# Last stage of a streaming encoder layer: where the pre-norm factor is multiplied in, in what order the last weight chunks are used, and which engine adds the residual

## What was changed

The pre-norm is no longer applied to the activations. ScalarE multiplies the residual stream with the norm's gain, block by block, straight into the high part, VectorE makes the low part of each block, and the products begin; the squares are taken meanwhile, GpSimd folds the 8 squared blocks into 2, TensorE sums those ahead of the fourth gate/up product group into bank 7, and VectorE multiplies each gate sum and each up sum with the reciprocal root (144 columns each, 44 operations more). The gate and up groups of the first chunk are done in halves of the contraction. The last chunk of w_out and of w_down goes output block by output block. VectorE adds both halves of both residuals, GpSimd none. The filling products are fewer (38 and 32 become 22, 30 becomes 20), and some weight splits stand at another place in ScalarE's and VectorE's order. What only declares semaphores is left out.

```diff
@@ -2232,6 +2232,12 @@
 DVE_SHARE = CHUNK * 5 // 8
 TAIL_BANKS = 8
 
+PRE_BANK = 7
+
+PRE_SUMS_AT = 3
+
+FOLDED = ((slice(0, 2), slice(2, 4)), (slice(4, 6), slice(6, 8)), (slice(0, 2), slice(4, 6)))
+
 GAINED_FIRST = 3
 
 
...
-        mix_norm, pre_norm, end_norm = [ColumnNorm(k, n, squares, s["ones"], bank[:, 0, 0:OWN_COLS], f) for n, f in (("mix", 1.0), ("pre", 1.0), ("end", 0.5))]
+        mix_norm, pre_norm, end_norm = [ColumnNorm(k, n, squares, s["ones"], bank[:, b, 0:OWN_COLS], f) for n, b, f in (("mix", 0, 1.0), ("pre", PRE_BANK, 1.0), ("end", 0, 0.5))]
         gain_of = [gains[:, n * KD:n * KD + KD] for n in range(3)]
         HALVES = slice(0, KH), slice(KH, KD)
 
@@ -2364,14 +2371,29 @@
                     return pe.matmul(dst[:, 0:OWN_COLS], lo, moving[:, 0:OWN_COLS], start=False, stop=last)
 
                 def rows_of_weights(c, moving, total, first, finish):
-                    for i in range(CHUNK_ROWS):
+                    closing = first + CHUNK_ROWS == total
+                    for i, n in [(i, n) for n in range(KD) for i in range(CHUNK_ROWS)] if closing else [(i, n) for i in range(CHUNK_ROWS) for n in range(KD)]:
                         m = first + i
-                        for n in range(KD):
-                            at = slice(i * D + n * P, i * D + n * P + P)
-                            last = product(bank[:, n, :], w_hi[c % SPLIT_RING][:, at], w_lo[c % SPLIT_RING][:, at], moving[:, m, :], m == 0, m == total - 1)
-                            if m == total - 1:
-                                last.then_inc(finish, 1)
+                        at = slice(i * D + n * P, i * D + n * P + P)
+                        last = product(bank[:, n, :], w_hi[c % SPLIT_RING][:, at], w_lo[c % SPLIT_RING][:, at], moving[:, m, :], m == 0, m == total - 1)
+                        if m == total - 1:
+                            last.then_inc(finish, 1)
                     return last
+
+                def gate_up_part(c, g, u, some):
+                    for kk in some:
+                        if c == GU_AT and g == 0:
+                            pe.wait_ge(x_lo, kk + 1)
+                        at = slice((2 * kk + g) * P, (2 * kk + g + 1) * P)
+                        last = product(bank[:, u % TAIL_BANKS, :], w_hi[c % SPLIT_RING][:, at], w_lo[c % SPLIT_RING][:, at], x2[:, kk, :], kk == 0, kk == KD - 1)
+                        if kk == KD - 1:
+                            last.then_inc(made, 1)
+
+                def pre_sums():
+                    pe.wait_ge(pooled, len(FOLDED))
+                    for n in range(2):
+                        last = pe.matmul(pre_norm.total, s["ones"], squares[:, n, :], start=n == 0, stop=n == 1)
+                    last.then_inc(pre_norm.summed, 1)
 
                 for c in range(OUT_CHUNKS):
                     weights_there(c)
@@ -2381,24 +2403,25 @@
                 pe.wait_ge(resT_ok, 1)
                 mix_norm.sums(pe)
 
-                pe.wait_ge(resT_ok, 2)
-                keep_clock(pe, bank[:, 1, 0:M2], oT[:, 0, 0:P], oT[:, 0, :], 38)
-                pre_norm.sums(pe, tuple(range(KH, KD)) + tuple(range(KH)))
-                keep_clock(pe, bank[:, 1, 0:M2], oT[:, 0, 0:P], oT[:, 0, :], 32)
-                for f in range(FC):
+                pe.wait_ge(resT_ok, KD)
+                keep_clock(pe, bank[:, 1, 0:M2], oT[:, 0, 0:P], oT[:, 0, :], 22)
+                weights_there(GU_AT)
+                for some in (range(KH), range(KH, KD)):
+                    for g in range(2):
+                        gate_up_part(GU_AT, g, g, some)
+                for f in range(1, FC):
                     c = GU_AT + f
                     weights_there(c)
                     for g in range(2):
                         u = 2 * f + g
+                        if u == PRE_SUMS_AT:
+                            pre_sums()
+                        if u == PRE_BANK:
+                            pe.wait_ge(pre_norm.root_ok, 1)
                         if u >= TAIL_BANKS:
                             v = u - TAIL_BANKS
                             pe.wait_ge((gate_ok, up_ok)[v % 2], v // 2 + 1)
-                        for kk in range(KD):
-                            if u == 0 and kk % KH == 0:
-                                pe.wait_ge(x_lo, kk // KH + 1)
-                            at = slice((2 * kk + g) * P, (2 * kk + g + 1) * P)
-                            last = product(bank[:, u % TAIL_BANKS, :], w_hi[c % SPLIT_RING][:, at], w_lo[c % SPLIT_RING][:, at], x2[:, kk, :], kk == 0, kk == KD - 1)
-                        last.then_inc(made, 1)
+                        gate_up_part(c, g, u, range(KD))
                 pe.wait_ge(up_ok, FC)
                 for c in range(DOWN_AT, CHUNKS):
                     weights_there(c)
@@ -2411,7 +2434,7 @@
                 end_norm.sums(pe)
 
                 pe.wait_ge(downT_ok, 2)
-                keep_clock(pe, bank[:, 1, 0:M2], oT[:, 0, 0:P], oT[:, 0, :], 30)
+                keep_clock(pe, bank[:, 1, 0:M2], oT[:, 0, 0:P], oT[:, 0, :], 20)
                 for h in range(2):
                     pe.wait_ge(yT_ok[h], 1)
                     for i in range(2):
@@ -2438,18 +2461,18 @@
                     if n == GAINED_FIRST:
                         mix_norm.act_root(act)
                     mix_norm.gain(act, n, normed, resT, gain_of[0])
-                for h in (1, 0):
+                for h in range(2):
                     act.wait_ge(h2_ok[h], 1)
+                    for n in range(KH * h, KH * h + KH):
+                        act.activation(x2[:, n, 0:OWN_COLS], hT[:, n, :], ACT.Copy, scale=gain_of[1][:, n:n + 1]).then_inc(x_hi, 1)
                     pre_norm.square(act, HALVES[h], hT)
-                pre_norm.act_root(act)
-                for h in range(2):
-                    act.wait_ge(x_ok, h + 1)
-                    act.activation(x2[:, HALVES[h], 0:OWN_COLS], normed[:, HALVES[h], :], ACT.Copy).then_inc(x_hi, 1)
                 for c in range(GU_AT + EARLY, GU_AT + SPLIT_RING):
                     split_high(c)
+                    if c == GU_AT + EARLY:
+                        pre_norm.act_root(act)
                 for f in range(FC + 1):
                     if f < FC:
-                        act.wait_ge(gate_ok, f + 1)
+                        act.wait_ge(gate_normed, f + 1)
                         act.activation(gate_sum[f % 2][:, :], gate_sum[f % 2][:, :], ACT.Silu).then_inc(silu_ok, 1)
                     if f:
                         act.wait_ge(prod_ok, f)
@@ -2481,41 +2504,47 @@
                         dve.wait_ge(flag, n + 1)
                         dve.tensor_reduce(resT[:, n, :], both(n), axis=AX.X, op=ALU.add).then_inc(ready, 1)
 
-                def residual(norm, flag, sums, dst):
-
-                    norm.invert(dve)
-                    for h in range(2):
-                        dve.wait_ge(norm.gained, KH * (h + 1))
-                        norm.scale(dve, normed[:, HALVES[h], :], flag)
-                    dve.wait_ge(flag, 2)
-                    dve.tensor_tensor(dst[:, HALVES[1], :], hT[:, HALVES[1], :], normed[:, HALVES[1], :], ALU.add).then_inc(sums[1], 1)
+                def residual(norm, flag, h, sums, dst):
+
+                    dve.wait_ge(norm.gained, KH * (h + 1))
+                    norm.scale(dve, normed[:, HALVES[h], :], flag)
+                    dve.wait_ge(flag, h + 1)
+                    dve.tensor_tensor(dst[:, HALVES[h], :], hT[:, HALVES[h], :], normed[:, HALVES[h], :], ALU.add).then_inc(sums[h], 1)
+
+                def x_low(h):
+                    for n in range(KH * h, KH * h + KH):
+                        dve.wait_ge(x_hi, n + 1)
+                        dve.scalar_tensor_tensor(x2[:, n, OWN_COLS:M2], hT[:, n, :], gain_of[1][:, n:n + 1], plain(x2[:, n, 0:OWN_COLS]), ALU.mult, ALU.subtract).then_inc(x_lo, 1)
 
                 for norm in (mix_norm, pre_norm, end_norm):
                     norm.start(dve)
                 for c in range(1, GU_AT + EARLY - 1):
                     split_low(c)
                 take_sums(out_made, resT_ok)
-                residual(mix_norm, mixed, h2_ok, hT)
-                for n, h in enumerate((1, 0)):
-                    dve.wait_ge(h2_ok[h], 1)
-                    dve.tensor_tensor(normed[:, HALVES[h], :], hT[:, HALVES[h], :], gain_of[1][:, HALVES[h]].unsqueeze(2).broadcast_to([P, KH, OWN_COLS]), ALU.mult).then_inc(x_gained, 1)
                 split_low(GU_AT + EARLY - 1)
+                mix_norm.invert(dve)
+                residual(mix_norm, mixed, 0, h2_ok, hT)
+                dve.wait_ge(mix_norm.gained, KD)
+                mix_norm.scale(dve, normed[:, HALVES[1], :], mixed)
+                x_low(0)
+                dve.wait_ge(mixed, 2)
+                dve.tensor_tensor(hT[:, HALVES[1], :], hT[:, HALVES[1], :], normed[:, HALVES[1], :], ALU.add).then_inc(h2_ok[1], 1)
+                x_low(1)
+                split_low(GU_AT + EARLY)
                 pre_norm.invert(dve)
```

(34 more changed lines are left out.)

## The program it belongs to

```python
def _rmsnorm(x, g):
    y = x * lax.rsqrt(jnp.mean(x * x, axis=-1, keepdims=True) + EPS)
    return y * g

def _swiglu(x, w_gu, w_down):
    gate, up = jnp.split(x @ w_gu, 2, axis=-1)
    return (jax.nn.silu(gate) * up) @ w_down

mix = concat(o_mla, o_fox) @ w_out                 # 1024 x 1024
h = h + _rmsnorm(mix, g_mix_post)
y = h + 0.5 * _rmsnorm(_swiglu(_rmsnorm(h, g_ffn2_pre), w_ffn2_gu, w_ffn2_down), g_ffn2_post)   # D_FF = 2816
```

## The kernel as it stood

| what | value |
|---|---|
| time before, median of 2 | 1233.77 us (1232.4 to 1235.13) |
| the profiled execution's own time, its slowest core's span | 1234.81 us, 1233.0 us |
| the other cores' spans | 1217.9 to 1232.5 us |
| TensorE, VectorE, ScalarE, GpSimd busy over the span | 95%, 65%, 45%, 39% |
| 1060 to 1072 us (end of w_out): PE busy, granted clock | 12.00 us, 0.81 |
| 1072 to 1088 us (the chain of norms): PE, DVE busy, clock | 15.85, 12.09 us, 0.81 |
| 1088 to 1105 us (first gate and up chunks): PE, DVE busy, clock | 17.00, 11.91 us, 0.84 |
| 1140 to 1176 us (gate and up): PE, DVE, ACT, POOL busy, clock | 36.00, 24.80, 21.59, 26.04 us, 1.00 |
| 1216 to 1233 us (the end): PE, DVE busy | 12.22, 8.63 us |
| in gate and up, start of one chunk's high part to the next | 3.95 us (1128.30, 1132.24) |

### Profiler output for the unedited kernel

One profiled execution on the slowest core, in us unless ns is written; L12 is line 12 of the kernel. 1 busy time (PEld: TensorE's weight loads), 2 busy tenths in 40 slices (PEclk: granted clock), 3 DMA queues, 4 the chain that ended last, 5 costly groups with the idle time before them and its releaser, 6 DMA issues. The chain is left out here.

```text
span 1233.0 us, 20586 instructions; the slowest of 8 cores (1217.9 to 1233.0 us)
## 1 busy us (share of the span) xinstructions
PE 1171.2 (95%) x7852; PEld 1089.9 (88%) x7852; DVE 798.2 (65%) x1341; ACT 548.8 (45%) x1021; POOL 485.0 (39%) x332
## 2 busy tenths in 40 slices
PE   3799999999999999999999999999889989999998
PEld 2699999999999999888887788999868777999998
DVE  5897676767677776645567975437375472577773
ACT  6733323323232323434446755335385661555553
POOL 2174545444444544544466510000051131537772
PEclk9999999999999999999999999999997876789999
DMA  8235464545554545898868731322010312769970
GB/s 226 75 120 166 132 201 138 155 145 181 150 165 137 167 146 147 212 246 220 234 176 234 218 106 35 84 70 60 14 60 2 98 48 90 196 169 235 275 253 20
DMA packets 167507, 179.01 MB, mean 145 GB/s; under 512 B 22210, under 2 KB 115730, under 8 KB 167154
## 3 DMA queue, kind: packets, MB, share of 16 engines
q1 hardware_dynamic: 167410, 177.70, 50.6%
HBM read 141.53 MB, written 36.13 MB: 144 GB/s over the span
## 5 line engine op out<-in xcount | busy, mean ns | idle before, releaser
L74 PE MATMUL ffn_bank<-x_hi,ffn_w_w_hi 128*128 128x256 f32 (+1 forms) x1232 | 350.6, 285 | 7.6 <-DVE x_lo L870 7.5
L75 PE MATMUL ffn_bank<-x_lo,ffn_w_w_hi 128*128 128x256 f32 (+1 forms) x1232 | 350.7, 285 | 0.0
L76 PE MATMUL ffn_bank<-x_hi,ffn_w_w_lo 128*128 128x256 f32 (+1 forms) x1232 | 349.2, 283 | 0.0
L74 PEld LDWEIGHTS ffn_bank<-x_hi,ffn_w_w_hi 128*128 128x128 f32 x1232 | 235.1, 191 | 8.7 <-DVE x_lo L870 8.7
L76 PEld LDWEIGHTS ffn_bank<-x_hi,ffn_w_w_lo 128*128 128x128 f32 x1232 | 235.3, 191 | 0.0
L75 PEld LDWEIGHTS ffn_bank<-x_lo,ffn_w_w_hi 128*128 128x128 f32 x1232 | 235.3, 191 | 0.0
L639 POOL TENSOR_TENSOR ffn_split_dn_lo<-ffn_in_dn_raw,ffn_split_dn_hi 128x512 fp32r<-128x512 f32 x88 | 125.1, 1425 | 122.5 <-ACT ffn_split_dn_hi L707 122.3
L618 POOL TENSOR_TENSOR ffn_w_w_lo<-gu_raw,ffn_w_w_hi 128x512 fp32r<-128x512 f32 x88 | 121.2, 1378 | 112.4 <-ACT ffn_w_w_hi L653 112.1
L618 POOL TENSOR_TENSOR ffn_w_w_lo<-ffn_w_s,ffn_w_w_hi 128x512 fp32r<-128x512 f32 x66 | 95.6, 1464 | 146.8 <-ACT ffn_w_w_hi L653 146.8
L74 PE MATMUL ffn_bank<-ffn_split_dn_hi,ffn_split_a_hi 128*128 128x512 f32 x308 | 121.2, 394 | 3.6 <-DVE all_acc L959 2.5
L76 PE MATMUL ffn_bank<-ffn_split_dn_hi,ffn_split_a_lo 128*128 128x512 f32 x308 | 120.4, 391 | 0.0
(11 more groups left out here) (451 smaller groups left out, 2587.6 us busy)
## 6 DMA issues: line engine op xcount, KB each, us to landing
gu_raw<-in_w_ffn_gu SPq DMA_DIRECT2D x44, 512.0 KB, 7.1
raw_a_raw<-in_w_ffn_gu SPq DMA_DIRECT2D x28, 512.0 KB, 8.6
ffn_w_w_raw<-in_w_ffn_down SPq DMA_DIRECT2D x11, 1024.0 KB, 5.0
a_rows<-ffn_w_a_st SPq DMA_DIRECT2D x22, 512.0 KB, 3.6
t_rows<-ffn_w_w_raw SPq DMA_DIRECT2D x44, 256.0 KB, 3.7
s_rows<-ffn_w_a_st SPq DMA_DIRECT2D x44, 256.0 KB, 2.9
ffn_in_dn_raw<-in_w_ffn_down SPq DMA_DIRECT2D x44, 256.0 KB, 4.5
ffn_in_dn_raw<-t_rows SPq DMA_DIRECT2D x44, 256.0 KB, 4.8
```

Source lines behind the costliest of these rows:

```text
L74: pe.matmul(out, w_hi, x_hi, start=first, stop=False)
L75: pe.matmul(out, w_hi, x_lo, start=False, stop=False)
L76: return pe.matmul(out, w_lo, x_hi, start=False, stop=last)
```

## Expected

TensorE was taken to bound the tail, leaving only the norm chain before the first gate product and the end to win. Sum: 9.4 - 1.2 - 2 + 1.5 = 7.7 us, so about 1226 us, range 1220 to 1231.5.

## On the chip

Slower: a run takes 1.0% more time than it did.

The kernel after takes 1246.54 us (median of 11 runs, 1245.82 to 1256.39), the kernel before on the same chips 1234.96 us. The ratio is 1.010, with a 95% interval of 1.0077 to 1.0124: some 12 us lost where 8 were forecast as gained. The medians are those of all executions and the ratios leave the slow ones out, so that a ratio can differ from the quotient of two medians by some tenths of a per cent.

A forecast was written before the change was run, and what follows sets the result against it.

The forecast's parts named there:

- the multiplications cost 0.31 to 0.38 us each: Gate and up chunks: two more VectorE multiplications raise its chunk from 2.7 to about 3.4 us, within 3.95.
- the half addition: Chain before the first gate product: one added half on VectorE alone, 0.72 us, against 1.87 beside GpSimd's.
- The first gate product starts 9.4 us sooner: Norm chain ahead of the gate products: first product at about 1077.9 instead of 1087.30 us, 9.4 us earlier.
- the late factor costs TensorE about 2 us once: Start of gate/up: VectorE awaits the factor, works off three chunks of sums before the fifth chunk's split; about 2 us.
- the products moved forward run at a granted clock of 0.81: First gate products: work moved forward runs slower, minus 1.2 us; clock reaches full speed at the same moment as before.
- the end gives 1.5 us: Kernel's end: block order saves some 0.7 us, earlier transposes through the residual without GpSimd about 0.8; 1.5 in all.
- The strongest way to the other side: Gate/up stage: waits and GpSimd push VectorE's chunk past 3.95 to 4.4 us for 22 chunks; 10 us lost, about 1236.

## Review

### Why the prediction was wrong

The kernel came out 1.0% slower (1246.5 us against 1235.0), and 1226 us, 0.7% faster, was forecast. **The main cause: in most of the 22 gate and up chunks VectorE's new multiplication of the gate sum reads two operands from SBUF while GpSimd subtracts on SBUF, and waits until GpSimd has ended (called the exclusion here): 1.49 us instead of 0.31.** With the reciprocal root read from PSUM instead, and the same multiplications in the same order, it took 0.30 us beside GpSimd, and the kernel took 0.9959 of the time before (0.9935 to 0.9983) instead of 1.010. On one core that edit shortened the tail by 10.9 us, from 168.7 to 157.8; the change had made it 10.3 us longer.

- **Step: the multiplications cost 0.31 to 0.38 us each, so VectorE's chunk grows from 2.7 to 3.4 us and fits into TensorE's 3.95. This step failed.** The chunk is 4.56 us. Its parts without the wait add up to 4.56 - 1.18 = 3.38 us, what was forecast; the 1.18 us of waiting for GpSimd were missing. They were missing because the kernel before showed this exclusion as GpSimd's loss: its subtraction took 2.84 us when VectorE's split had started first, and 1.9 us when not. The multiplication put VectorE second. The prediction priced the same exclusion for the half addition, 1.87 us beside GpSimd and 0.72 alone, and not for the multiplication. The Trainium skill states the exclusion in "SBUF — State Buffer", section "Who interferes with whom": a VectorE instruction with two SBUF inputs contends with a GpSimd instruction that reads SBUF, and issue order decides which one blocks. The traces agree on both sides: the reduce from PSUM kept its 0.45 us inside GpSimd's 1.93 us, and the two-input operation did not. With GpSimd's share cut to 32 columns and VectorE's split raised from 1280 to 2016 columns, VectorE had more to do and its chunk fell to 4.15 us, the time to 1.0018 of that before.

- **Step: the first gate product starts 9.4 us sooner.** Nearly right: the gap between the last w_out and the first gate product fell from 14.6 to 6.4 us on one core, 8.2. On the slowest cores it fell from 15.6 to 6.9 us, 8.7. The half addition by VectorE alone took 0.76 us, where 0.72 was taken.

- **Step: the late factor costs TensorE about 2 us once, at the fifth chunk. The place was right and the size far off.** TensorE waited 4.7 us there, and then ran at a granted clock of 0.50 (1.2 GHz), with 19 matmuls in 4.5 us, where 5 us had held 38. Even with no multiplication at all it waited 3.4 us, and the stage took 94.0 us instead of 86.8: 7.2 us, nearly all of the 8.2 won in the gap. Besides the wait, the low clock behind it makes about 2.6 of these, by an estimate: on core 3 77 matmuls ran in the 15 us around the wait, 9.0 us at the 43 per 5 us of full clock, where 11.6 us were left beside the wait. The start of the products moved up by 8 us and the splits of the weights did not. Without the multiplications the fifth chunk's high part started 21.2 us after the last w_out product (1085.27, from 1064.1), before the change 23.5 us (1084.63, from 1061.1), so only 2.3 us sooner. With the multiplications left out and the fifth chunk split earlier, the sixth was late by 3.0 us instead and the stage still took 92.9 us. ScalarE's waits there ended with VectorE's sums, and one of 2.1 us ahead of the fourth chunk's high part with TensorE's sums for the root, none with a transfer: VectorE and ScalarE were behind, not the DMA. Part of VectorE's delay was the exclusion again. Without the multiplications its split of the fourth chunk took 3.18 us instead of 1.48 and a product 1.78 instead of 0.31, each begun just behind a GpSimd subtraction. How much of the wait that makes stays open; with GpSimd's share cut to 32 columns from the fourth chunk on, and VectorE's splits longer for it, TensorE still waited 3.0 us.

- **Step: the products moved forward run at a granted clock of 0.81, which costs 1.2 us, and full clock comes at the same moment as before.** It did not come then. On the slowest core before, the clock was 0.81 until 1100 us and 1.00 from 1105; on the slowest after, it was 0.81 until 1095, fell to 0.50 at 1100 to 1105, and was 1.00 only from 1110. On core 3 it was already 1.00 at the start of the products in both. No run takes this term by itself.

- **Step: the end gives 1.5 us.** It gave 1.1 in the profile (13.3 to 12.2 us). The order of the last chunks and VectorE's additions alone, with the old pre-norm, made the tail 2.4 us shorter on one core (158.4 to 156.0) and the kernel 0.9994 of the time (0.998 to 1.0009): neither a cost nor a gain that the time can show.

- **The strongest way to the other side was named**, VectorE's chunk growing past 3.95 us through GpSimd beside it, and priced at a chunk of 4.4 us and 1236 us. It was the main case. The price of 10 us for the stage was near: with the multiplications left out the stage was 8.7 us shorter (102.7 to 94.0). It lacked what came on top, a wait of 2.6 us before w_down (VectorE was behind there too) with a clock of 0.50 behind it on most cores, and the 7.2 us that stood without any multiplication.

In all, on one core: gap -8.2, gate and up +15.9, junction +2.0, w_down +1.7, end -1.1, together +10.3 us. Of the 15.9, 8.1 went with the factor's place (102.7 to 94.6) and 7.2 are there without multiplications. On the slowest core of each profile (mean granted clock 0.957 before, 0.951 after) the tail went from 161.3 to 173.4 us, 12.1 us, which is the loss in the time (11.6). What the chunks' lateness without the multiplications costs on such cores was not seen, since no core of that profile ran at so low a clock.

### What to carry to other kernels

Before giving VectorE an operation with two SBUF operands, look in the timeline at what GpSimd does in that moment. If a GpSimd operation on SBUF has started, price the new one at the rest of that operation and not at its own rows; here an operand in PSUM avoided it, and so did GpSimd's share cut to 32 columns. And when a chain ahead of a weight-fed stage gets shorter, ask when the weights of the first chunks are ready: TensorE can only gain what the engines that prepare them gain too, and where the clock falls behind it, a wait there is paid nearly twice (3.4 us of waiting and about 2.6 of low clock here).

### What the runs showed of the hardware that was not expected

- The exclusion between a VectorE operation with two SBUF operands and a GpSimd subtraction on SBUF falls on whoever comes second, for the rest of the other's operation: GpSimd's 768 columns took 1.9 or 2.84 us, VectorE's 144 columns 0.31 or 1.49, where the delayed multiplication ended at 1144.20 us and GpSimd's subtraction at 1144.02. It can invert the sense of a share: 57% more columns for VectorE (2016 for 1280) shortened its chunk by 0.41 us.
- A wait of TensorE of 3.4 us brought its granted clock from 1.00 to 0.50 on a core that had run at full clock. The stretch 1090 to 1095 us held 18 matmuls in its 4.1 busy us, where full speed gives about 33 (326 in 40 us). A wait of 2.6 us before w_down brought the clock down on six of the eight cores of the kernel after, and left it at 1.00 on the other two.
